# Joined one-hot comparisons and a GLU spread over the last group in a two-layer hybrid encoder

### Which function is being tuned?

```python
for l in range(DEPTH):                       # 2 layers, S = 256, D = 1024
    h = _rmsnorm(x, norm_mix[l]); proj = h @ w_in[l]
    q, k, v, u = ...                          # 512 columns each
    attn = _dilated_attention_mixture(q, k, v, rel_bias)             # 8 heads of 64
    y = gelu(_s5_bidirectional(u, ...))
    ab = y @ w_glu[l]
    ssm = ab[..., :512] * sigmoid(ab[..., 512:])
    mix = concatenate([_rmsnorm(attn, g_attn[l]), _rmsnorm(ssm, g_ssm[l])], axis=-1)
    x = x + mix @ w_out[l]
    x = x + _peer(_rmsnorm(x, norm_ffn[l]), w_query[l], sub_keys[l], expert_u[l], expert_v[l])
return _rmsnorm(x, norm_final)

# _peer, per head of 8: the top 16 of 128 x 128 product keys, gates = softmax(top_s)
    out = einsum('te,ted->td', gates * gelu(einsum('td,ted->te', h, expert_u[e])), expert_v[e])
```

### What was edited?

Gate stage: VectorE makes the first one-hots of two batches with one comparison (128 x 1024 instead of 128 x 512); ScalarE makes the second one-hot of one batch in three instead of one in two, VectorE the others. Mixer: in the last quarter TensorE does three of the four k-steps of the GLU for the first token tile between the scan's products and three of the second tile's before the last GELU; the attention half is normed on its own and goes through w_out first, whose load comes in two halves and waits for GpSimd's last outputs instead of the last product; the last y_sum and GELU come after the attention norm.

```diff
+        hot1_pair = [v_raw[i].rearrange("p (j n) -> p j n", j=2 * HOT) for i in range(2)]
...
-                sp.wait_ge(s_y, 4 + (l + 1) * NT * NQ)
-                sp.dma_start(w_out_sb, w_out[bass.ds(l, 1), :, :].rearrange("o p n -> (o p) n")
-                             .rearrange("p (k n) -> p k n", k=DC)).then_inc(s_wout, 16)
+                sp.wait_ge(s_outc, SLOTS + (l + 1) * NT * NQ)
+                sp.wait_ge(s_outs, SLOTS + (l + 1) * NT * NQ)
+                for j in range(2):
+                    sp.dma_start(w_out_sb[:, 4 * j:4 * j + 4, :],
+                                 w_out[bass.ds(l, 1), :, 4 * j * D:(4 * j + 4) * D].rearrange("o p n -> (o p) n")
+                                 .rearrange("p (k n) -> p k n", k=4)).then_inc(s_wout[j], 16)
 ...
+                def glu(a, ks, last=False):
+                    for half in range(2):
+                        for k in ks:
+                            m = pe.matmul(ps[:, 2 * a + half, :], yT[:, k, a * P:(a + 1) * P],
+                                          w_glu_sb[:, k, half * AW:(half + 1) * AW],
+                                          start=(k == 0), stop=(k == 3))
+                    if last:
+                        m.then_inc(s_glu, 1)
+                def glu_ahead(s):
+                    if s == 1:
+                        pe.wait_ge(s_turns, (l + 1) * NQ * PAIRS)
+                        pe.wait_ge(s_v_sb, 1 + (l + 1) * NQ)
+                        pe.wait_ge(s_wglu, 16 * (l + 1))
+                        pe.wait_ge(s_yT, 1 + l * NQ + 2)
+                        glu(0, (0, 1))
+                    if s == 2:
+                        pe.wait_ge(s_yT, 1 + l * NQ + 3)
+                        glu(0, (2,))
...
                         projections(q + 1, s, True)
+                    else:
+                        glu_ahead(s)
                     attention(q, s, True)
                 c_pair(NQ - 1, PAIRS - 1)
-                pe.wait_ge(s_wglu, 16 * (l + 1))
-                pe.wait_ge(s_yT, 1 + NQ * (l + 1))
-                pe.wait_ge(s_attn, 1 + NQ * (l + 1))
-                for a in range(TT):
-                    for half in range(2):
-                        for k in range(4):
-                            m = pe.matmul(ps[:, 2 * a + half, :], yT[:, k, a * P:(a + 1) * P],
-                                          w_glu_sb[:, k, half * AW:(half + 1) * AW],
-                                          start=(k == 0), stop=(k == 3))
-                    m.then_inc(s_glu, 1)
-                def w_out_half(a, half):
-                    for k in range(DC):
+                def mix_transposes(a, j, bank):
+                    pe.wait_ge(s_mixn, 4 * l + 2 * j + a + 1)
+                    for c in range(4):
+                        o = (4 * j + c) * P
+                        m = pe.transpose(ps[:, bank, c * P:(c + 1) * P], mixn[:, a, o:o + P], ident)
+                    m.then_inc(s_mixtr, 1)
+                def w_out_half(a, half, j):
+                    pe.wait_ge(s_mixT, 4 * l + 2 * j + a + 1)
+                    pe.wait_ge(s_wout[j], 16 * (l + 1))
+                    for k in range(4 * j, 4 * j + 4):
                         m = pe.matmul(ps[:, 4 + 2 * a + half, :], mixT[:, k, a * P:(a + 1) * P],
                                       w_out_sb[:, k, half * 512:(half + 1) * 512],
                                       start=(k == 0), stop=(k == DC - 1))
-                    m.then_inc(s_wo, 1)
-                pe.wait_ge(s_mixn, 2 * l + 1)
-                transposes(mixn, 0, s_mixtr)
-                pe.wait_ge(s_mixT, 4 * l + 2)
-                pe.wait_ge(s_wout, 16 * (l + 1))
-                w_out_half(0, 0)
-                pe.wait_ge(s_mixn, 2 * l + 2)
-                transposes(mixn, 1, s_mixtr)
-                w_out_half(0, 1)
-                pe.wait_ge(s_mixT, 4 * l + 4)
-                w_out_half(1, 0)
+                    if j:
+                        m.then_inc(s_wo, 1)
+                pe.wait_ge(s_attn, 1 + NQ * (l + 1))
+                glu(1, (0, 1, 2))
+                mix_transposes(0, 0, 5)
+                mix_transposes(1, 0, 6)
+                pe.wait_ge(s_yT, 1 + NQ * (l + 1))
+                glu(0, (3,), True)
+                glu(1, (3,), True)
+                w_out_half(0, 0, 0)
+                w_out_half(0, 1, 0)
+                w_out_half(1, 0, 0)
+                mix_transposes(0, 1, 0)
+                w_out_half(1, 1, 0)
+                mix_transposes(1, 1, 2)
+                w_out_half(0, 0, 1)
+                w_out_half(0, 1, 1)
+                w_out_half(1, 0, 1)
                 pe.wait_ge(s_xn, 4 * l + 3)
                 transposes(xn, 0, s_tr)
-                w_out_half(1, 1)
-                keep_busy(6, 3)
+                w_out_half(1, 1, 1)
+                keep_busy(4, 3)
                 pe.wait_ge(s_xn, 4 * l + 4)
                 transposes(xn, 1, s_tr)
...
-                    pe.wait_ge(s_hot2[t % 2], l * (N_BATCH // 2) + t // 2 + 1)
+                    if t % 3 < 2:
+                        pe.wait_ge(s_hot2[0], l * (N_BATCH - N_BATCH // 3) + t // 3 * 2 + t % 3 + 1)
+                    else:
+                        pe.wait_ge(s_hot2[1], l * (N_BATCH // 3) + t // 3 + 1)
...
-                gelu_y(NQ - 1)
+                act.drain()
                 act.wait_ge(s_attn, 1 + NQ * (l + 1))
                 for a in range(TT):
-                    squares(attn[:, a, :], AW, 16 + 2 * a, probs_f[:, a * AW:(a + 1) * AW])
+                    squares(attn[:, a, :], AW, 16 + a, probs_f[:, a * AW:(a + 1) * AW])
+                act.drain()
+                act.activation(stat[:, 20:22], stat[:, 16:18], ACT.Sqrt, bias=eps_c, scale=1.0 / AW)\
+                    .then_inc(s_rms, 1)
+                gelu_y(NQ - 1)
+                table_of(ACT.Sigmoid)
                 for a in range(TT):
                     act.wait_ge(s_glu, l * TT + a + 1)
                     act.activation(ssm[:, a, :], ps[:, 2 * a + 1, :], ACT.Sigmoid).then_inc(s_sig, 1)
-                    table_of(ACT.Sqrt)
-                    act.drain()
+                table_of(ACT.Sqrt)
+                for a in range(TT):
                     act.wait_ge(s_ssm, l * TT + a + 1)
-                    squares(ssm[:, a, :], AW, 17 + 2 * a, probs_f[:, a * AW:(a + 1) * AW])
-                    act.drain()
-                    act.activation(stat[:, 20 + 2 * a:22 + 2 * a], stat[:, 16 + 2 * a:18 + 2 * a], ACT.Sqrt,
-                                   bias=eps_c, scale=1.0 / AW).then_inc(s_rms, 1)
+                    squares(ssm[:, a, :], AW, 18 + a, probs_f[:, a * AW:(a + 1) * AW])
+                act.drain()
+                act.activation(stat[:, 22:24], stat[:, 18:20], ACT.Sqrt, bias=eps_c, scale=1.0 / AW)\
+                    .then_inc(s_rms, 1)
...
-                    if t > 1:
-                        act.wait_ge(s_hot2[1], l * (N_BATCH // 2) + t // 2)
+                    if t > 2:
+                        act.wait_ge(s_hot2[1], l * (N_BATCH // 3) + t // 3)
...
-                hot_second(1)
+                hot_second(2)
                 for t in range(N_BATCH):
-                    if t % 2 and t + 2 < N_BATCH:
-                        hot_second(t + 2)
+                    if t % 3 == 2 and t + 3 < N_BATCH:
+                        hot_second(t + 3)
...
                 attn_out(NQ - 1)
+                dve.wait_ge(s_rms, 6 * l + 3)
+                dve.reciprocal(stat[:, 20:22], stat[:, 20:22])
+                dve.drain()
+                for a in range(TT):
+                    dve.tensor_scalar(mixn[:, a, 0:AW], attn[:, a, :], stat[:, 20 + a:21 + a], None, ALU.mult)\
+                        .then_inc(s_mixn, 1)
                 y_sum(NQ - 1)
-                def gated_mix(a):
+                def mixed(a, j, bank):
+                    dve.wait_ge(s_mixtr, 4 * l + 2 * j + a + 1)
+                    tt(mixT[:, 4 * j:4 * j + 4, a * P:(a + 1) * P], ps[:, bank, :].rearrange("p (c t) -> p c t", c=4),
+                       g_cat[:, 4 * j:4 * j + 4].unsqueeze(2).broadcast_to([P, 4, P]), ALU.mult).then_inc(s_mixT, 1)
+                def gated(a):
                     dve.wait_ge(s_sig, l * TT + a + 1)
                     tt(ssm[:, a, :], ps[:, 2 * a, :], ssm[:, a, :], ALU.mult).then_inc(s_ssm, 1)
-                    dve.wait_ge(s_rms, 6 * l + 2 + a + 1)
-                    r = 20 + 2 * a
-                    dve.reciprocal(stat[:, r:r + 2], stat[:, r:r + 2])
-                    dve.drain()
-                    dve.tensor_scalar(mixn[:, a, 0:AW], attn[:, a, :], stat[:, r:r + 1], None, ALU.mult)
-                    dve.tensor_scalar(mixn[:, a, AW:D], ssm[:, a, :], stat[:, r + 1:r + 2], None, ALU.mult)\
-                        .then_inc(s_mixn, 1)
...
-                gated_mix(0)
-                gained(mixT, 0, g_cat, s_mixtr, 4 * l, s_mixT)
-                gated_mix(1)
+                mixed(0, 0, 5)
+                mixed(1, 0, 6)
+                for a in range(TT):
+                    gated(a)
```

(34 more changed lines are left out.)

### What did one profiled run look like?

The page is one execution under the profiler, slowest core; times in us unless marked ns, Lnnn a source line. Parts: engine busy times, 40 slices in busy tenths (PEclk is TensorE's granted clock), DMA queues, the critical chain, the costliest instruction groups (busy, mean ns, idle before and its releaser), DMA issues.

```text
span 2165.6 us, 39055 instructions
## 1 busy us (share of the span) xinstructions
PE 2047.3 (95%) x12718; PEld 1752.3 (81%) x12718; DVE 1518.9 (70%) x2966; ACT 1028.9 (48%) x1761; POOL 667.8 (31%) x548
## 2 busy tenths in 40 slices
PE   7998999978999999999999899998889999999997
PEld 5754899877888999999866549998778899999996
DVE  7882699876778666666688728777777776666665
ACT  4442454586336444444344335547753554444443
POOL 4992466663000000000069906666520000000000
PEclk9999999999999999999999899999999999999999
DMA  5212545202558555555322135542035665555553
GB/s 185 98 66 117 180 164 171 98 21 79 194 194 298 185 189 187 184 186 188 130 98 103 49 147 185 172 158 77 11 127 192 205 214 185 184 188 189 184 185 115
DMA packets 90254, 329.41 MB, mean 152 GB/s; under 512 B 10499, under 2 KB 14723, under 8 KB 88108
## 3 DMA queue, kind: packets, MB, share of 16 engines
q1 hardware_dynamic: 90140, 328.18, 44.6%
q10 hardware_dynamic: 16, 0.02, 0.0%
HBM read 324.99 MB, written 3.16 MB: 152 GB/s over the span
## 4 chain that ended last, share of the span: by engine, by line
PE 67%; POOL 12%; DVE 7%; issue 7%; DVEq 3%; ACT 2%; DMA 1%; POOLq 1%; ACTq 1%; SPq 0%
PE ps L771 32%; PE ps L750 27%; POOL arena L1664 7%; DVE arena L1220 3%; POOL v_raw L1664 3%; PE ps L721 3%; POOL u_raw L1664 2%; PE ps L712 1%; PE ps L781 1%; PE ps L833 1%; DVEq L1530 1%; ACT apart L1136 1%; DVE arena L1497 1%; DVE arena L1490 1%; DVE arena L1491 1%
## 5 line engine op out<-in xcount | busy, mean ns | idle before, releaser
L771 PE MATMUL ps<-v_hl,w_hl 128*128 128x512 f32 x3072 | 731.2, 393 | 6.5 <-DVE v_hl L1220 6.5
L771 PEld LDWEIGHTS ps<-v_hl,w_hl 128*128 128x128 f32 x3072 | 567.4, 189 | 125.6 <-DVE v_hl L1220 9.7
L750 PEld LDWEIGHTS ps<-h_hl,u_hl 128*128 128x128 f32 x4800 | 599.4, 192 | 12.8
L750 PE MATMUL ps<-h_hl,u_hl 128*128 128x256 f32 x4800 | 609.0, 284 | 0.0
L1664 POOL TENSOR_TENSOR arena<-arena 128x256 f32<-128x256 f32 (+1 forms) x240 | 198.2, 870 | 612.8 <-DVE arena L1220 611.6
L1065 ACT ACTIVATE v_hl<-v_raw 128x1024 fp32r<-128x1024 f32 x208 | 220.8, 1061 | 315.7 <-PE ps L771 293.8
L1220 DVE TENSOR_TENSOR u_hl<-u_raw,u_hl 128x1024 fp32r<-128x1024 f32 x148 | 181.3, 1225 | 189.0 <-ACT u_hl L1027 185.9
L1027 ACT ACTIVATE u_hl<-u_raw 128x1024 fp32r<-128x1024 f32 x144 | 152.9, 1062 | 241.9 <-PE ps L750 240.0
L1220 DVE TENSOR_TENSOR v_hl<-v_raw,v_hl 128x1024 fp32r<-128x1024 f32 x208 | 253.8, 1220 | 11.0 <-ACT v_hl L1065 10.6
L750 PE MATMUL ps<-h_hl,v_hl 128*128 128x256 f32 x1344 | 171.6, 285 | 0.1
L750 PEld LDWEIGHTS ps<-h_hl,v_hl 128*128 128x128 f32 x1344 | 164.9, 192 | 1.7 <-issue 0.5
(11 more groups left out here) (171 smaller groups left out, 2365.7 us busy)
## 6 DMA issues: line engine op xcount, KB each, us to landing
u_raw<-in_expert_u SPq DMA_DIRECT2D x208, 512.0 KB, 3.3
v_raw<-in_expert_v SPq DMA_DIRECT2D x208, 512.0 KB, 3.3
v_raw<-in_expert_u SPq DMA_DIRECT2D x48, 512.0 KB, 4.2
u_raw<-in_expert_v SPq DMA_DIRECT2D x48, 512.0 KB, 3.3
arena<-in_w_in SPq DMA_DIRECT2D x16, 512.0 KB, 3.6
arena<-in_w_in SPq DMA_DIRECT2D x8, 1024.0 KB, 5.0
arena<-in_ssm_b SPq DMA_DIRECT2D x16, 512.0 KB, 4.4
arena<-in_w_out SPq DMA_DIRECT2D x2, 4096.0 KB, 13.6
```

The costliest lines, as they stand in the source:

```text
L750: m = pe.matmul(ps[:, bank, o:o + S], hl[:, wp, k, :], h_hl[:, hp_, k, :], start=(k == 0 and j == 0), stop=(k == DC - 1 and j == 2))
L771: m = pe.matmul(ps[:, 2 * a + half, :], w_hl[s][:, wp, a * P:(a + 1) * P], v_hl[s][:, vp, half * 512:(half + 1) * 512], start=(first and j ...
```

### How fast was the old version?

| | |
|---|---|
| median of 3 | 2169.05 us (2167.06 to 2170.39) |
| profiled execution, its own time | 2167.4 us |
| its span | 2165.6 us |
| busy over the span | PE 2047.3 us (95%), DVE 1518.9 (70%), ACT 1028.9 (48%), POOL 667.8 (31%) |
| last scan groups of layer 2, 1140 to 1233 us | PE 86.48, DVE 80.68, ACT 44.09, POOL 92.08 of 93 us |
| tail of its mixer, 1233 to 1300 us | PE 59.71, DVE 18.72, ACT 18.20, POOL 15.19 of 67 us; granted clock 0.92 |
| its gate stage, 1484 to 1592 us | PE 81.97, DVE 81.39, ACT 87.10, POOL 64.58 of 108 us; granted clock 0.97 |
| load of w_out | 4096 KB, 13.6 us from issue to landing |

### What happened to the run time?

The kernel now needs 1.1% less time.

| | before | after |
|---|---|---|
| median | 2168.6 us (2167.06 to 2170.39, 4 runs) | 2145.28 us (2141.82 to 2148.3, 4 runs) |
| ratio, 95% interval | | 0.9892 (0.9873 to 0.9911) |
| span of the profiled execution | 2165.6 us | 2140.0 us |

The account below looks back on a forecast made before the run. The prediction took ScalarE to pace the gate stage, then VectorE, and TensorE's idle time and GLU to cost the mixer tail. Its terms, 2 x (5 + 6.5) = 23 us, gave 2146 us, range 2133 to 2161.

Parts of the forecast that it names:

- ScalarE paces the gate stage: Gate stage: ScalarE's one-hots set the pace at 1.39 us a batch; one in three takes 0.33 us a batch away.
- VectorE becomes the limit, at 1.31 us a batch: Gate stage: VectorE, 81.4 busy us over 64 batches, limits at about 1.3; near-equal loops rarely reach their minimum, so 1.31.
- 5 us off a gate stage: Gate stage of each layer: at 1.31 us a batch it becomes 5 us shorter.
- Joining the comparisons saves only a start: Gate stage, VectorE: joining first one-hots saves only a start per joined comparison; one comparison more in six batches costs 0.11 us a batch.
- the strongest way to a slower kernel: Joined comparison gives 1.5 us a batch (7 us a layer more), early GLU 1 us more: 2185 us; slower had chance 0.04.
- The tail: Mixer tail: GLU matmuls moved into idle time and the wait for the GELU take about 6.5 us a layer off.
- The 1 us expected back: Last scan group: six GLU matmuls (5.2 us) moved into its idle time give back perhaps 1 us.
- The late y_sum and GELU: Mixer tail: they stand about 4 us later, behind table loads, but TensorE has 5.2 us of GLU there.
- After the store of x nothing changes: Each layer: the mixer's gain lasts up to the store of x, and nothing after it changes.
- The sum: Whole kernel: 5 us gate stage plus 6.5 us tail in each of two layers, 23 us off, to 2146 us.

### Why was the prediction right in sum, and which steps missed?

The kernel went from 2168.6 to 2145.28 us (ratio 0.9892, 0.9873 to 0.9911); forecast were 2146 us and a range of 2133 to 2161. The main cause lies in two stages of each layer, in about equal parts. The gate stage shortened by 7.0 and 9.3 us: about 5.2 because ScalarE, which paced it, makes a third of the second one-hots instead of half, 2.1 because VectorE makes two first one-hots with one comparison, and another 2.3 of layer 2 go with a lower granted clock in the kernel before. The mixer tail shortened by 7.4 and 7.9 us, of which 4.6 and 5.4 are GLU matmuls that TensorE now does while the scan keeps it waiting. Elsewhere the profiled execution lost 6.0 us again. With the gate part alone the kernel took 2158.3 us, with the mixer part alone 2156.9 (before: 2167.05 on that chip).

- **ScalarE paces the gate stage: right.** With ScalarE back at one in two and all else as after, the gate stages took 111.7 us instead of 99.6. With ScalarE at one in three and the first comparisons separate they took 103.3 and 101.7, and 106.9 with neither half of the change.
- **VectorE becomes the limit, at 1.31 us a batch: right in rate, the limit only in part shown.** Two stretches of eight batches ran at 1.35 and 1.27 us, and the stage follows VectorE's queue: separate comparisons occupy it 0.06 us longer for two batches, about 2 us in 64, and made the stage 2.1 us longer (layer 2). ScalarE's copies and GpSimd wait for VectorE too (22.0 and 29.0 us). But VectorE is busy 86% of the stage and itself waits 10.3 us for TensorE's products, so the four engines hold each other in a loop, and no single one is full.
- **5 us off a gate stage: this term was mis-sized; it was 7.0 and 9.3.** The forecast was 0.08 us for each of 64 batches. Between two expert products, ten batches without a copy of an expert row went from 16.01 and 16.02 to 14.72 and 15.40 us, 0.095 a batch, or 6.1 us for 64; the first eight batches, ahead of the first product, gave 1.4 us (12.04 to 10.64), almost twice the 0.76 of that rate. The forecast took the joining as the start that it saves; with it left out 2.1 of the 7.3 us (106.9 to 99.6) were gone, and the relief of ScalarE alone gave 5.2. Those ten-batch pieces in which ScalarE also copies an expert row cost 1.3 us more before (17.29) and after (16.35 on average against 15.06): this extra did not shrink, and VectorE's own part of that rounding still waits for the copy (2.5 us in layer 2). The other 2.3 us of layer 2 lie in pieces where the granted clock was lower in the kernel before, 0.83 from 1490 to 1500 us and 0.90 from 1520 to 1537 us; with the gate stage unchanged another run took 106.9 us in both layers. Rows before, TensorE's busy share and clock (columns: stretch, us, busy PE, PEld, DVE, ACT, POOL, granted clock, DMA share, GB/s):

```profile
1490.00:1500.00 10.00, 8.38 (x55) 8.13 (x56) 7.81 (x15) 7.34 (x18) 6.14 (x6) 0.83 0.34 105
...
1537.15:1553.16 16.01, 12.76 (x107) 12.11 (x106) 12.10 (x26) 13.01 (x36) 10.37 (x10) 1.00 0.01 2
```

- **Joining the comparisons saves only a start: right in size, but its sign hangs on the other half of the change.** With ScalarE at one in three, joining took 2.1 us off the stage in layer 2 (3.6 in layer 1, of which 1.6 go with a granted clock of 0.95 in the run without it). With ScalarE at one in two it added 4.8, of which about 1.2 stand in the first eight batches at a granted clock of 0.87: the longer comparison delayed the multiplication that ScalarE waits for, and this wait grew from 16.8 to 21.3 us. As the strongest way to a slower kernel the prediction had named that the joined comparison makes GpSimd and TensorE wait in turn, up to 1.5 us a batch; here a batch took 1.31, and where the joining did cost, ScalarE waited.
- **The tail: 6.5 us a layer, after 1 us given back in the last scan group; right but for that 1 us.** The tail itself gave 7.4 and 7.9. With the six GLU matmuls put back behind the scan it was 4.6 and 5.4 longer, so they are that much of it. The other 2.8 and 2.5 go with two waits of TensorE that are gone, 1.65 us for the last GELU and 0.94 us ahead of w_out's products; no run takes the order of the norms, of w_out and of its load apart. Two fillers fewer saved 0.86 us and the wait behind them grew by as much (0.77 to 1.63). The 1 us expected back did not show as a delay in the last group: from the same GpSimd operation about 28 us ahead (layer 2: it starts at 1215.68 us before, 1205.72 after) to the start of the last scan products (1244.00, 1233.72) the kernel gained 0.3 us. The 1.5 and 0.8 us by which the stretches up to the last scan product grew lie earlier, and are no larger than what kernels with the same scan differ by (layer 1: 173.2 to 176.2 us). The late y_sum and GELU cost nothing, as forecast: the GELU ended 1.1 us before TensorE needed it.
- **After the store of x nothing changes: this step failed.** From the first query product to the first expert product the kernel needed 1.0 and 2.1 us more. The query products, which wait 2.87 us for the keys, ran longer:

```profile
1278.01 1.09 PE L541 MATMUL ps<-cst,arena 128*128 128x128 f32 x8 [1.63 <-DVE arena L1324]
1281.97 5.80 PE L813 MATMUL ps<-arena 128*128 128x256 f32 x16 [2.87 <-DMA arena<-in_keys]
```

  5.80 us for the 16 instructions, 3.72 in the kernel before; the mean granted clock over them was 0.63 (0.76 from 1275 to 1289 us), and it was 1.00 from 1294.5 to 1305 before. The Trainium skill, TensorE: Matmul & The Clock Gate, What's actually happening, says that the array runs at 1.2 GHz after idling and 2.4 GHz when busy; the traces agree, with the same 16 instructions at 3.62 us and a granted clock of 1.00 in the later heads. Two more filler matmuls gave 7.54 and 6.53 us for this stretch instead of 7.50 and 6.92, kernels with the old tail needed 6.53 three times and once 4.85, and one with four fillers and the GLU behind the scan 6.53 and 6.40. That last one has the same two idle times just ahead (1.62 and 2.85 to 2.95 us), so they alone do not make the difference; what does stays open.
- **The sum.** 23 us were forecast, 23.3 came by the medians, 25.6 by the profiles. That it came so close is luck, as the terms were further off: the gate stages gave 16.3 us in place of 10, the tails 15.3 in place of 13, the query products took 3.0 back, and the other stages, which the change leaves alone but for the scan's last groups, 2.9. The gate part alone brought 8.75 us in time, while its stages shortened by 15.7 in the profile; the missing 7 us stood in untouched stages (3.5 us up to the end of the first scan), and their cause is open. So what each part does is read here from the stages, and not from the times alone.

### What carries over to other kernels?

Relieve the engine whose idle time is smallest in the stage (here ScalarE, busy 87 of 109 us), and price it piece by piece, start and end of the loop too. A joined instruction saves its start, but all that stands behind it in the queue moves back: here that cost 3.6 to 4.8 us a stage (the lower figure without the stretch at a lower granted clock) as long as another engine at its limit waited for what stood behind, and saved 2.1 us once that engine had slack. Matrix work that needs only early results belongs into the waits of a stage that another engine paces; of 5.2 us moved there, 4.6 and 5.4 came off the tail in the two layers.

### What did the runs show of the hardware?

- A VectorE comparison of 128 x 512 takes 683 ns and one of 128 x 1024 1214, so two separate ones have 152 ns more duration. The Trainium skill, VectorE: DVE Perf Modes, The TRN2 errata, puts the fixed part of an operation near 150 cycles at 0.96 GHz, which would be an estimated 156 ns; the trace agrees. But durations overlap: with single comparisons the next instruction starts 0.60 us after one, after a joined one 1.14 us, so joining frees 0.06 us of VectorE for two batches, and not 0.15. The rows of the run with single comparisons:

```profile
1535.95 0.68 DVE L1259 TENSOR_TENSOR v_raw<-ps,sel_T 128x512 f32<-128x512 f32 x1
1536.56 0.68 DVE L1259 TENSOR_TENSOR w_hl<-ps,sel_T 128x512 fp32r<-128x512 f32 x1
1537.15 0.34 DVE L1259 TENSOR_TENSOR arena<-arena,ps 128x192 f32<-128x192 f32 x1
```

- A ScalarE table load took 1.28 us each time. In the tail of layer 2 after the change four of them ran, and no TensorE instruction waited for one: TensorE waited there only 1.63 us for VectorE and 2.87 us for the keys.
- The same gate stage took 99.6 to 100.0 us in seven cases and 101.2 in one, where the granted clock was 0.95 over 32.6 us of it.
- Stages that no edit touched differed by 1 to 4.6 us between kernels (first scan's end from 173.2 to 177.8 us in eight), which is as much as one of these parts is worth in one layer.
